# Eight conditioning units of the second layer, summed by GpSimd and ScalarE or multiplied on TensorE as four pairs

### Which function is being tuned?

```python
cond = jax.nn.silu(c)                                  # (1, 1024)
for l in range(2):
    mod = cond @ w_ada[l] + b_ada[l]                   # (1, 6144)
    sh1, sc1, g1, sh2, sc2, g2 = split(mod, 6)
    h = rms_norm(x, norm1_gain[l]) * (1 + sc1) + sh1
    x = x + g1 * (four_groups_of_attention(h @ w_in[l]) @ w_out[l])
    h = rms_norm(x, norm2_gain[l]) * (1 + sc2) + sh2
    u, v = split(causal_conv3(h @ w_ffn_up[l]), 2)     # 256 tokens, d_ff 2816
    x = x + g2 * ((silu(u) * v) @ w_ffn_down[l])
```

### What does the change do?

The eight units of layer 1 get the layout of the other pairs. ScalarE's scaling, GpSimd's products and sums, the rows' sum on TensorE and VectorE's `take_columns` go; at steps 4, 6, 8 and 10 TensorE multiplies a pair with `ada`, in bank 7, and VectorE takes it with `take_mod`. A `direct` buffer of these units is given back when TensorE has multiplied it (`direct_used`), no longer when GpSimd has summed it (`ada_summed`). The order of SyncE's loads and the number of `direct` buffers stay as they were.

```diff
         def wait_used(eng, a):
-            if DIRECT[a][1:] in sum_no and DIRECT[a][0] == "ada":
-                eng.wait_ge(ada_summed, sum_no[DIRECT[a][1:]] + 1)
-            else:
-                eng.wait_ge(direct_used, product_no[DIRECT[a]] + 1)
+            eng.wait_ge(direct_used, a + 1)
...
             for j in range(STEPS):
-                for e in mlp_ada(l, j):
-                    sum_no[e[1:]] = len(sum_no)
+                for e in mlp_ada(l, j)[:1]:
+                    pair_no[e[1:]] = len(pair_no)
...
-            def ada_sum(l, u):
-                a, n = direct_at[("ada", l, u)], sum_no[(l, u)]
-                w = direct[a % DSLOTS]
...
-                for j in range(STEPS):
-                    for e in mlp_ada(l, j):
-                        ada_sum(e[1], e[2])
...
-            def ada_columns(l, u, n):
-                pe.wait_ge(mod_ready, ada_no(l, u))
-                pe.wait_ge(ada_summed, sum_no[(l, u)] + n)
-                for ct in range(2 * n):
-                    c0 = (u % 2) * UC + ct * P
-                    mm = pe.matmul(bank[7][:, ct:ct + 1], ada_row[:, c0:c0 + P], ones[:, 0:1], start=True, stop=True)
-                mm.then_inc(ada_turned, n)
-                turned[0] = ada_no(l, u + n)
...
                     up(j, 1)
                     down(j - 1)
                     for e in mlp_ada(l, j - LAG)[:1]:
-                        ada_columns(e[1], e[2], 2)
+                        ada(e[1], e[2])
+                        turned[0] = ada_no(e[1], e[2] + 2)
                 down(STEPS - 1)
...
                     nc.scalar.activation(gated(j)[0], prod, ACT.Copy).then_inc(mlp_hi_ready, 1)
-                    for e in mlp_ada(l, j):
-                        if e[1:] in scaled_no:
-                            ada_scale(e[1], e[2])
...
                     for e in mlp_ada(l, j - LAG - 1)[:1]:
-                        take_columns(e[1], e[2], 2)
+                        take_mod(e[1], e[2])
...
                 for e in mlp_ada(l, STEPS - 1 - LAG)[:1]:
-                    take_columns(e[1], e[2], 2)
+                    take_mod(e[1], e[2])
```

More of the change, by code:

```diff
@@ L394, in trunk @@
         cond = sb("cond", [P, KT, 32])
-        ada_row = sb("ada_row", [P, 512])
-        ada_turn = ada_row[:, 384:512]
+        ada_turn = sb("ada_turn", [P, P])
         ident = sb("ident", [P, P])
         mean_w = sb("mean_w", [P, 1])
-        ones = sb("ones", [P, P])
         minus_half = sb("minus_half", [P, TT])
@@ L489, in trunk @@
         direct_used = sem("direct_used")
[L490 to L493, removed]
         mod_ready = sem("mod_ready")
         mod_done = sem("mod_done")
-        ada_turned = sem("ada_turned")
         x_new = sem("x_new")
@@ L645, in unit_shape @@
             return KT * unit_width(i)
-        pair_no, sum_no = {}, {}
+        pair_no = {}
         for u in range(0, SETUP_ADA, 2):
@@ L855, in _ @@
             nc.gpsimd.memset(minus_half[:, :], -0.5)
-            nc.gpsimd.memset(ones[:, :], 1.0)
             nc.gpsimd.memset(half[:, :], 0.5).then_inc(consts, 1)
@@ L1447, in squares_of @@
                     square(n, k)
[L1449 to L1457, removed]
             def modulated(n, l, shift, k0=0, k1=KT):
@@ L1746, in first_modulated @@
                 modulated(0, 0, 0, 4 * c, 4 * c + 4)
[L1748 to L1752, removed]
             def wait_mod(n):
@@ L2063, in ada_layout @@
     units = w_ada.reshape(DEPTH, 2, KT // 2, P, NA // 2, 4, 4, 32).transpose(0, 4, 1, 3, 2, 6, 5, 7)
[L2064 to L2067, removed]
+    return np.ascontiguousarray(units).reshape(DEPTH, NA, P, KT * UC)
 def kernel(**inputs):
```

### Where does the old version spend its time?

How to read it: one execution, slowest core, us unless ns; L and a number is a source line. 1 busy time by engine, 2 the same in 40 slices (tenths; PEclk the granted TensorE clock), 3 DMA queues, 4 the chain that set the end, 5 groups by cost and what they waited for, 6 DMA issues and landing times.

```text
span 723.6 us, 15426 instructions
## 1 busy us (share of the span) xinstructions
PE 699.5 (97%) x6461; PEld 660.3 (91%) x6461; DVE 504.2 (70%) x905; ACT 398.1 (55%) x644; POOL 121.9 (17%) x96
## 2 busy tenths in 40 slices
PE   6999999999999999999999999979999999999995
PEld 5898989899999999999999998869999999999993
DVE  2464788736888879887757568973687666666666
ACT  3258756735756464646445775573475555544552
POOL 2001003004044635363010010210400000000002
PEclk9999999999999999999999999999999999999998
DMA  9989998465386767687744875556526567555511
GB/s 320 382 221 249 395 341 323 178 234 175 118 291 233 260 207 256 210 291 254 286 131 137 299 265 191 187 221 234 175 83 215 164 211 249 187 175 175 183 50 58
DMA packets 98151, 159.43 MB, mean 220 GB/s; under 512 B 6035, under 2 KB 85028, under 8 KB 91940
## 3 DMA queue, kind: packets, MB, share of 16 engines
q1 hardware_dynamic: 98084, 158.46, 63.9%
HBM read 156.81 MB, written 1.64 MB: 219 GB/s over the span
## 4 chain that ended last, share of the span: by engine, by line
PE 78%; DVE 9%; ACT 6%; issue 3%; DMA 2%; SPq 1%; POOL 0%; DVEq 0%; POOLq 0%; ACTq 0%
PE bank L979 23%; PE bank L980 22%; PE bank L981 22%; PE bank L992 3%; DVE w_lo L1693 2%; ACT work L1578 2%; DMA direct<-in_w_ada 2%; DVE score L1864 1%; ACT w_hi L1437 1%; DVE top L1863 1%; PE bank L1025 1%; PE bank L1299 1%; SPq L747 1%; PE bank L1330 1%; DVE work L1889 1%
## 5 line engine op out<-in xcount | busy, mean ns | idle before, releaser
L1693 DVE TENSOR_TENSOR w_lo<-raw,w_hi 128x2048 fp32r<-128x2048 f32 (+1 forms) x97 | 238.4, 2458 | 95.2 <-ACT w_hi L1437 95.0
L979 PE MATMUL bank<-act_hi,w_hi 128*128 128x256 f32 (+1 forms) x1024 | 293.1, 286 | 0.3 <-DVE act_lo L1708 0.2
L980 PE MATMUL bank<-act_lo,w_hi 128*128 128x256 f32 (+1 forms) x1024 | 289.6, 283 | 0.0
L981 PE MATMUL bank<-act_hi,w_lo 128*128 128x256 f32 (+1 forms) x1024 | 289.6, 283 | 0.0
L1437 ACT ACTIVATE w_hi<-raw 128x2048 fp32r<-128x2048 f32 (+1 forms) x97 | 183.0, 1888 | 135.3 <-PE bank L981 133.2
L979 PEld LDWEIGHTS bank<-act_hi,w_hi 128*128 128x128 f32 (+1 forms) x1024 | 195.5, 191 | 4.3 <-issue 3.1
L980 PEld LDWEIGHTS bank<-act_lo,w_hi 128*128 128x128 f32 (+1 forms) x1024 | 195.6, 191 | 0.4
L981 PEld LDWEIGHTS bank<-act_hi,w_lo 128*128 128x128 f32 (+1 forms) x1024 | 195.5, 191 | 0.0
L1985 DVE SCALAR_TENSOR_TENSOR work<-bank,vec,work 128x254 f32<-128x254 f32 (+1 forms) x176 | 76.5, 476 | 11.2 <-ACT work L1637 9.6
L979 PE MATMUL bank<-mlp_hi,w_hi 128*128 128x256 f32 x192 | 54.7, 285 | 0.0
L980 PE MATMUL bank<-mlp_lo,w_hi 128*128 128x256 f32 x192 | 54.3, 283 | 0.0
(11 more groups left out here) (214 smaller groups left out, 949.0 us busy)
## 6 DMA issues: line engine op xcount, KB each, us to landing
direct<-in_w_ada SPq DMA_DIRECT2D x48, 1024.0 KB, 8.9
raw<-in_w_ffn_up SPq DMA_DIRECT2D x44, 1024.0 KB, 5.2
raw<-in_w_in SPq DMA_DIRECT2D x22, 1024.0 KB, 6.7
raw<-in_w_ffn_down SPq DMA_DIRECT2D x22, 1024.0 KB, 4.9
raw<-in_w_out SPq DMA_DIRECT2D x8, 1024.0 KB, 4.9
bias<-toeplitz SPq DMA_DIRECT2D x4, 384.0 KB, 11.3
heads_out<-in_x SPq DMA_DIRECT2D x1, 1024.0 KB, 5.0
out<-heads_out SPq DMA_DIRECT2D x4, 256.0 KB, 2.2
```

Source lines behind the costliest of these rows:

```text
L979: pe.matmul(dst, lh, rh, start=first, stop=False, skip_group_check=check)
L980: pe.matmul(dst, lh, rl, start=False, stop=False, skip_group_check=check)
L981: return pe.matmul(dst, ll, rh, start=False, stop=last, skip_group_check=check)
L1693: nc.vector.tensor_tensor(w_lo[n % RAW][:, s], raw[n % RAW][:, s], w_hi[n % RAW][:, s].bitcast(F32), ALU.subtract).then_inc(lo_done, 1)
```

### What were the times without the change?

| | |
|---|---|
| measured time, median of 3 (lowest to highest) | 727.2 us (727.04 to 727.21) |
| the profiled execution's own time | 725.33 us |
| its span in the trace | 723.6 us |
| TensorE matmul busy (PE) | 699.5 us, 97% |
| VectorE (DVE), ScalarE (ACT), GpSimd (POOL) busy | 504.2, 398.1, 121.9 us |
| granted TensorE clock, mean | 0.996 |
| PE busy in the windows of 205 to 360 us (layer 0's MLP) | 155.00 of 155.00 us |
| DVE, ACT, POOL busy there | 128.81, 89.45, 69.20 us |

### What was predicted before the run?

TensorE, never pausing in layer 0's MLP, was taken as the bound until late loads stall it: 727.2 + 21.4 delay (TensorE's own 4.6 us included) + about 1 for the clock = 749.5 us, range 744 to 755.

### What happened to the run time?

The edit cost 3.3% of the run time.

| | before | after |
|---|---|---|
| measured time, median of 4 (lowest to highest) | 727.12 us (726.49 to 727.21) | 750.75 us (750.31 to 753.23) |
| ratio, 95% interval | | 1.0333 (1.0318 to 1.0349) |
| the profiled execution's own time, its span | 725.33, 723.6 us | 750.31, 748.6 us |
| TensorE, VectorE, ScalarE, GpSimd busy | 699.5, 504.2, 398.1, 121.9 us | 706.5, 479.5, 384.2, 52.5 us |
| mean granted TensorE clock | 0.996 | 0.985 |

The change makes the kernel 23.6 us slower. TensorE gains only 7.0 us of busy time, so most of the loss is idle time. The slices of the profile's page show where: each digit of `PE` is the busy share of one fortieth of the span, in tenths, each digit of `PEclk` the granted clock there.

A forecast was written before the change was run, and what follows sets the result against it.

The forecast's parts named there:

- The wait in SyncE's program: End of layer 0's MLP: last down unit, behind loads awaiting late buffers, issued near 372.9 us instead of 344.9.
- the landing: Transfer of layer 0's last down unit after its issue: taken as 8 us, so it lands at 381 us.
- ScalarE's split: ScalarE's work on layer 0's last down unit once it has landed: 1.91 us.
- VectorE's split: VectorE's work on layer 0's last down unit, before the last down product: 2.29 us.
- step 10's second taps: Layer 0's MLP, run in order after the last unit's splits: with product and low half, 4.0 us.
- The pairs' own cost: TensorE in layer 0's MLP: each of four pairs takes 1.14 us more than a row-sum, 4.6 us together.
- The work taken off the other engines: Layer 0's MLP: relieving GpSimd, ScalarE and VectorE buys nothing, since TensorE never pauses (155.00 of 155.00 us busy).
- rival outcome: End of layer 0's MLP: down unit not held, VectorE's splits quicker, about 726 us; chance of faster 0.02.
- The clock: TensorE's clock falling in the idle stretch could add one or two us; about 1 in the sum.
- delay of 21.4 us: Layer 0's last down product starts near 389.3 us, not 367.9; contains TensorE's longer pairs and some 17 us idle.

### Why was the prediction right?

**The main cause.** The kernel is slower (750.75 us against 727.12, ratio 1.0333, 1.0318 to 1.0349) because SyncE issues its loads in program order, and the last down unit of layer 0's MLP stands behind four conditioning loads. The last two of these wait for the `direct` buffers of the last changed pair. GpSimd used to give these back by 344.5 us, and the down unit was issued at 344.86 us. TensorE now gives them back at step 10, and the down unit is issued at 373.40. TensorE then stands idle for 17.76 us, until VectorE has written the low half of step 10. With only these loads put behind the down unit and layer 1's first units, and all pairs left on TensorE, the kernel took 732.3 us; with only the release made as late in the kernel before, and no pair moved, it took 747.93 us. The two runs show the cause from both sides.

**The wait in SyncE's program, as forecast.** The prediction had the down unit issued near 372.9 us and its first product near 389.3; the trace has 373.40 and 390.73. Its steps were the landing (8 us forecast, 9.05 measured, behind two conditioning units issued at 372.15 and 373.03 us), ScalarE's split (1.92), VectorE's split (2.29) and step 10's second taps (of the causal convolution), product and low half (386.70 to 390.59, 3.9 us against 4.0 forecast). The landing was the loosest of them: with two conditioning units right ahead the down unit took 9.05, 9.30 and 10.4 us in three runs, and 4.8 us where the conditioning loads stood behind it. What made the wait worth more than the transfer alone is that ScalarE and VectorE run in order too: their splits of the down unit stand ahead of those taps. TensorE had finished the products that the taps read by 371.1 us, yet ScalarE idled 21.84 us and VectorE 21.97 us until the splits could start, and the taps came behind them. Splits put behind the taps in these two programs were not tried.

**The pairs' own cost, as forecast.** The prediction gave each pair 1.14 us more of TensorE than the row-sum of one group. From the start of the first pair to that of the fourth it is now 109.90 us (261.11 to 371.01), where the row-sums spanned 106.34 (260.72 to 367.06): 1.19 us a pair, 4.7 for four. In the changed kernel with the conditioning loads put behind the down unit this term stands almost alone: 5.2 us over the time before (3.5 to 6.8 by the interval of the ratio).

**The work taken off the other engines bought nothing, as forecast.** From 205 to 360 us GpSimd's busy time went from 69.20 to 0.00 us, ScalarE's from 89.45 to 73.67 and VectorE's from 128.81 to 100.57, while TensorE's was 155.00 of 155.00 us both times. The groups of instructions from 205 to 345 us show where VectorE's part comes from (count, busy us, mean ns, idle before); first the kernel before, then the one after:

```profile
L1693 DVE TENSOR_TENSOR w_lo<-raw,w_hi 128x2048 fp32r<-128x2048 f32 x24 | 72.6, 3024 | 22.1 <-ACT w_hi L1437 22.0
L2011 DVE TENSOR_TENSOR mlp_lo<-work,mlp_hi 128x512 fp32r<-128x512 f32 x8 | 14.3, 1788 | 0.0
```

```profile
L1619 DVE TENSOR_TENSOR w_lo<-raw,w_hi 128x2048 fp32r<-128x2048 f32 x24 | 55.0, 2292 | 49.9 <-ACT w_hi L1376 49.9
L1931 DVE TENSOR_TENSOR mlp_lo<-work,mlp_hi 128x512 fp32r<-128x512 f32 x8 | 5.5, 686 | 0.0
```

The same 24 splits take 2.29 us each instead of 3.02 with GpSimd at rest, 17.6 us of VectorE's time; in the kernel before with the late release, where GpSimd sums as it did, they take 3.00. The eight subtractions that write the low half of the gated product (`mlp_lo`) fall from 1.79 to 0.69 us, another 8.8 us. All of it turned into waiting: ahead of the splits VectorE now idles 49.9 us for ScalarE's `w_hi`, where it idled 22.1. The prediction's rival outcome, that quicker splits would bring the time to about 726 us, needed a TensorE that waits for them, and in this stage it never does.

**The clock, a little more than allowed for.** The prediction left one or two microseconds for a slower clock and put about 1 into its sum. After the idle 17.76 us the granted clock is 0.50 (the level of 1.2 GHz), and products that start 0.12 us apart at 1.00 (2.4 GHz) start 0.21 apart until 394.5 us. The table by windows has the clock third from the end (window, its length, busy us and counts of TensorE's products, its weight loads, VectorE, ScalarE, GpSimd, then clock, DMA share, GB/s):

```profile
390.00:394.50 4.50, 3.77 (x18) 3.80 (x19) 2.56 (x6) 2.54 (x3) 0.00 (x0) 0.50 0.61 185
394.70:398.00 3.30, 3.30 (x30) 3.30 (x30) 1.89 (x5) 1.60 (x5) 1.48 (x2) 1.00 0.54 189
```

From the first down product to the sum of squares behind them it takes 7.50 us (390.73 to 398.23) where it took 5.83 (367.87 to 373.70), so 1.67 us went there.

**The sum.** 17.8 idle + 4.7 for the pairs + 1.7 for the clock is 24.2 us, against 25.0 between the spans of the two profiled executions (723.6 and 748.6 us); some 0.4 us lie ahead of the first changed pair and 0.5 in layer 1, and for these no cause was looked for. The forecast of 749.5 us was 1.25 us low. Its delay of 21.4 us and about 1 for the clock lie 2.6 us under the 25.0 of the spans: the landing was 1.05 short, the issue of the down unit 0.5, the clock 0.7, and the 0.5 in layer 1 was not in it. Only half of that shows in the forecast's error, because the profiled execution of the kernel before was 1.8 us quicker than its median and that of the changed kernel 0.4; to that extent the closeness is luck. The late release alone cost 20.8 us and the pairs alone 5.2, together 26.0 against 23.6 measured; their intervals (19.5 to 22.3 and 3.5 to 6.8) allow that.

### What carries over to other kernels?

Before a buffer's consumer is changed, look up which load waits for that buffer and what stands behind that load in the issuing engine's program: a release that comes later on the same path can hold back a transfer that has nothing to do with the change. Put loads whose buffer comes free late behind those whose buffer is free already, or move the consumer a step ahead; here the first took 18.5 us back and the second 16.8. Moving work from engines with slack to the one that is never idle cost its full length here, 4.7 us on TensorE, although VectorE and ScalarE were relieved by 28 and 16 us.

### What did the runs show of the hardware?

GpSimd's products and sums, whose operands lie in on-chip memory, stretched VectorE's 128x2048 splits from 2.29 to 3.02 us on average, that is by a third. The average hides two kinds. In the trace of the kernel before, from 205 to 345 us, the 12 splits beside which GpSimd computes nothing take 2.28 or 2.29 us, and the 12 that overlap with it 2.62 to 5.55 us. One of each kind, and the GpSimd product that the second one meets:

```profile
239.88 2.29 DVE L1693 TENSOR_TENSOR w_lo<-raw,w_hi 128x2048 fp32r<-128x2048 f32 x1 [1.45 <-ACT w_hi L1437]
245.64 4.69 DVE L1693 TENSOR_TENSOR w_lo<-raw,w_hi 128x2048 fp32r<-128x2048 f32 x1 [0.98 <-ACT w_hi L1437]
244.56 3.63 POOL L872 TENSOR_TENSOR direct<-direct,cond 128x2048 f32<-128x2048 f32 x1 [5.84 <-DMA direct<-in_w_ada]
```

The product ends at 248.19 us and the split 2.14 us behind it, about its own length. The taps, which read `bank` (TensorE's output) and one on-chip buffer, take some 0.48 us in both kernels. The Trainium skill, "SBUF — State Buffer", section "SBUF: two separate sides", says that GpSimd and VectorE share a pair of ports that one instruction holds to its end, a VectorE operation with two operands in SBUF among those that need it. The traces agree with that: the same splits are slow in the two kernels in which GpSimd sums (3.02 and 3.00 us) and quick in the three in which it doesn't (2.29 us).

A wait of 17.76 us left TensorE at 1.2 GHz for its first 17 products, until 394.5 us, while behind the 1.69 us that it idled with the pairs one step earlier the granted clock stayed at 1.00. The Trainium skill, "TensorE: Matmul & The Clock Gate", section "Part 1: The HAM clock gate (the "warmup" mystery)", says that TensorE's clock is a gate with two levels, the lower one after it has idled; the rows from 390.73 to 394.50 us agree with that.
